# Layer norms of a streaming encoder: ScalarE takes mean and square, sums and residuals change places

### Which function is being tuned?

```python
x = layer_norm(ALPHA * x + 0.5 * swiglu(x, w_ffn1_in, w_ffn1_out), g[0], b[0])
x = layer_norm(ALPHA * x + mix, g[1], b[1])                  # pooling, latent attention, gated linear attention
x = layer_norm(ALPHA * x + memory_attend(x, mem_k, mem_v, mem_w_q, mem_w_o), g[2], b[2])
x = layer_norm(ALPHA * x + 0.5 * swiglu(x, w_ffn2_in, w_ffn2_out), g[3], b[3])

def layer_norm(x, g, b):
    mu = mean(x, -1); var = mean(square(x - mu), -1)
    return (x - mu) * rsqrt(var + EPS) * g + b
```

### What was edited?

- The mean and its square are made by ScalarE from PSUM (`means`), no longer by VectorE; VectorE's head of a half is a subtraction and a clamp, and then waits for the mean.
- TensorE makes the last sums of the first half ahead of the second half of group 6, not behind its first two tiles; VectorE forms the residual of group 6 ahead of the split of the sums.
- The residuals of groups 6 and 7 in the second half come after chunk 3 in VectorE's loop (were after chunk 2), their squares after chunk 3 in ScalarE's (were after chunk 2).
- The conversion of the next projection's chunk 3 comes after ScalarE's chunk 2 (was after chunk 3).
- ScalarE's table is loaded at the start of the projection, and three semaphores of small stores become one, so that each wait is for all seven stores of a layer.

```diff
@@ TensorE
             def second_half(l, i, parts):
-                for g, (j, tiles) in enumerate(parts):
-                    if g == 0:
-                        part(l, j, of(1, tiles[:2]))
-                        norm_last(l, i, 0)
-                        tiles = tiles[2:]
+                norm_last(l, i, 0)
+                for j, tiles in parts:
                     part(l, j, of(1, tiles), w_used[j % SLOTS])
@@ ScalarE
+                    def means(h):
+                        act.wait_ge(S["st_s"], 2 * n + h + 1)
+                        f(YS[:, hs(h)], PS[:, 4 + h, 0:TH], ACT.Square, scale=1.0 / D).then_inc(S["moments"], 1)
+                        f(MEAN[:, hs(h)], PS[:, 4 + h, 0:TH], ACT.Copy, scale=1.0 / D).then_inc(S["moments"], 1)
...
-                    act.preload_act_table_set("natural_log_exp_and_others")
                     square_last(j, 0)
+                    means(0)
                     rstd(0)
                     for c in range(KC):
                         chunk(0, c)
-                        if c == 2:
+                        if c == 2 and not last:
+                            hi_to(c0 + 3)
+                        if c == 3:
                             square_last(j, 1)
-                        if c == 3 and not last:
-                            hi_to(c0 + 3)
+                        if c == 5:
+                            means(1)
                         if c == 6:
                             rstd(1)
...
                 def proj_out(l, c0, n):
                     most = L * CHUNKS - 1 - l * CHUNKS
+                    act.preload_act_table_set("natural_log_exp_and_others")
...
-                act.wait_ge(S["st_pool"], (l + 1) * 64)
-                act.wait_ge(S["st_ck"], (l + 1) * 32)
+                act.wait_ge(S["st_small"], (l + 1) * 112)
@@ VectorE
                 def head(h):
-                    ve.wait_ge(S["st_s"], 2 * n + h + 1)
-                    settle(ve)
-                    ve.tensor_scalar(MEAN[:, hs(h)], PS[:, 4 + h, 0:TH], 1.0 / D, None, ALU.mult)
-                    ve.drain()
-                    tt(YS[:, hs(h)], MEAN[:, hs(h)], MEAN[:, hs(h)], ALU.mult)
                     ve.wait_ge(S["st_q"], 2 * n + h + 1)
+                    ve.wait_ge(S["moments"], 2 * (2 * n + h) + 1)
                     settle(ve)
                     ve.drain()
-                    stt(RSTD[:, hs(h)], PS[:, 6 + h, 0:TH], 1.0 / D, YS[:, hs(h)], ALU.mult,
-                        ALU.subtract).then_inc(S["st_rd"], 1)
+                    stt(RSTD[:, hs(h)], PS[:, 6 + h, 0:TH], 1.0 / D, YS[:, hs(h)], ALU.mult, ALU.subtract)
                     ve.drain()
                     ve.tensor_scalar(RSTD[:, hs(h)], RSTD[:, hs(h)], 0.0, EPS / ALPHA ** 2, ALU.max, ALU.add).then_inc(S["var"], 1)
+                    ve.wait_ge(S["moments"], 2 * (2 * n + h) + 2)
+                    settle(ve)
+                    ve.drain().then_inc(S["st_rd"], 1)
...
                 ve.drain().then_inc(S["sums_ok"], 1)
+                residual_last(0, 0)
                 ve.wait_ge(S["sums_hi"], n + 1)
                 settle(ve)
                 tt(SUMS_[:, 0:2 * T], LN_[:, 0:2 * T], SUMS_[:, 2 * T:4 * T].bitcast(F32),
                    ALU.subtract).then_inc(S["stats_ready"], 1)
-                residual_last(0)
+                residual_last(0, 1)
                 head(0)
...
-                    if g == 2:
-                        residual_last(1)
+                    if g == 3:
+                        residual_last(1, 0)
+                        residual_last(1, 1)
```

More of the change, by code:

```diff
@@ L324, in build @@
         names = ("const_in small_in x_in0 x_in1 x_in2 x_in3 x_hi x_ready mem_in mem_hi mem_ready "
-                 "group_end h_ready ff_sum ff_hi ff_lo ff_mm ff_part ff_copy y_upd y_sq q_add sums_ok sums_hi stats_ready half_mm y_last sq_last st_s st_q st_rd var rstd ln_d y_fin "
+                 "group_end h_ready ff_sum ff_hi ff_lo ff_mm ff_part ff_copy y_upd y_sq q_add sums_ok sums_hi stats_ready half_mm y_last sq_last st_s st_q st_rd moments var rstd ln_d y_fin "
                  "caches_in gla_in pooled pool_mm pool_hi pool_lo kr_ready krp_ok krot_mm "
@@ L331, in build @@
                  "cmem_in mk_hi mk_lo cqh_mm cqh_hi cqh_ok cq_hi csc_mm cmx_ok cexp_ok cp_ok cpt_mm cpt_d cpv_mm cpv_hi cpv_lo "
-                 "st_pool st_ck st_kr st_gla st_mem st_y waited").split()
+                 "st_small st_gla st_mem st_y waited").split()
         S = {n: sem(n) for n in names}
@@ L1467, in _ @@
                 act.wait_ge(S["kr_ready"], l + 1)
-                act.dma_start(io["krope"][l], KR[64:96, 0:T]).then_inc(S["st_kr"], 16)
+                act.dma_start(io["krope"][l], KR[64:96, 0:T]).then_inc(S["st_small"], 16)
                 hi_to(win + 11)
@@ L1471, in _ @@
                 for c in (0, 1):
-                    act.dma_start(io["ckv"][l][:, c * T:(c + 1) * T], CK[:, c * NK:c * NK + T]).then_inc(S["st_ck"], 16)
+                    act.dma_start(io["ckv"][l][:, c * T:(c + 1) * T], CK[:, c * NK:c * NK + T]).then_inc(S["st_small"], 16)
                 act.wait_ge(S["caches_in"], (l + 1) * 96)
@@ L1478, in _ @@
                     act.dma_start(io["pool_p"][l][:, c * HIST:(c + 1) * HIST],
-                                  U[:, c * UW + NP_:c * UW + NP_ + HIST]).then_inc(S["st_pool"], 16)
+                                  U[:, c * UW + NP_:c * UW + NP_ + HIST]).then_inc(S["st_small"], 16)
                     act.dma_start(io["pool_s"][l][:, c * HIST:(c + 1) * HIST],
-                                  U[:, (c + 1) * UW - HIST:(c + 1) * UW]).then_inc(S["st_pool"], 16)
+                                  U[:, (c + 1) * UW - HIST:(c + 1) * UW]).then_inc(S["st_small"], 16)
                 act.wait_ge(*chunk_done(l, win + 9))
@@ L1769, in layer_norm, with residual_last @@
                 first = l * SPLITS[4] + SPLITS[i]
[L1771 to L1776, removed]
-                        settle(ve)
-                        y = Yf[:, ch(m, h)]
-                        stt(y, PS[:, 2 * pair(NAME[i], m)[0] + h, 0:TH], scale, y, ALU.mult, ALU.add).then_inc(S["y_last"], 1)
-                def head(h):
-                    ve.wait_ge(S["st_s"], 2 * n + h + 1)
-                    settle(ve)
-                    ve.tensor_scalar(MEAN[:, hs(h)], PS[:, 4 + h, 0:TH], 1.0 / D, None, ALU.mult)
-                    ve.drain()
-                    tt(YS[:, hs(h)], MEAN[:, hs(h)], MEAN[:, hs(h)], ALU.mult)
+                def residual_last(h, g):
+                    m = SPLIT[i][g]
+                    if h == 0:
+                        ve.wait_ge(S["half_mm"], first + g + 1)
+                    else:
+                        ve.wait_ge(*chunk_done(l, j0 + m))
+                    settle(ve)
+                    y = Yf[:, ch(m, h)]
+                    stt(y, PS[:, 2 * pair(NAME[i], m)[0] + h, 0:TH], scale, y, ALU.mult, ALU.add).then_inc(S["y_last"], 1)
+                def head(h):
                     ve.wait_ge(S["st_q"], 2 * n + h + 1)
+                    ve.wait_ge(S["moments"], 2 * (2 * n + h) + 1)
                     settle(ve)
                     ve.drain()
-                    stt(RSTD[:, hs(h)], PS[:, 6 + h, 0:TH], 1.0 / D, YS[:, hs(h)], ALU.mult,
-                        ALU.subtract).then_inc(S["st_rd"], 1)
+                    stt(RSTD[:, hs(h)], PS[:, 6 + h, 0:TH], 1.0 / D, YS[:, hs(h)], ALU.mult, ALU.subtract)
                     ve.drain()
                     ve.tensor_scalar(RSTD[:, hs(h)], RSTD[:, hs(h)], 0.0, EPS / ALPHA ** 2, ALU.max, ALU.add).then_inc(S["var"], 1)
+                    ve.wait_ge(S["moments"], 2 * (2 * n + h) + 2)
+                    settle(ve)
+                    ve.drain().then_inc(S["st_rd"], 1)
                 def sub(h, c):
@@ L2159, in _ @@
                     pool_out(c)
-                ve.wait_ge(S["st_ck"], (l + 1) * 32)
+                ve.wait_ge(S["st_small"], (l + 1) * 112)
                 settle(ve)
@@ L2249, in _ @@
                 queries(1)
-                ve.wait_ge(S["st_pool"], (l + 1) * 64)
+                ve.wait_ge(S["st_small"], (l + 1) * 112)
                 ve.wait_ge(S["v_mm"], l * 5 + 5)
@@ L2288, in _ @@
                 ve.drain().then_inc(S["kd_sub"], 1)
-                ve.wait_ge(S["st_kr"], (l + 1) * 16)
+                ve.wait_ge(S["st_small"], (l + 1) * 112)
                 ve.wait_ge(S["gv_mm"], l + 1)
```

### Where does the old version spend its time?

How to read it: one execution, slowest core, us unless ns; L and a number is a source line. 1 busy time by engine, 2 the same in 40 slices (tenths; PEclk the granted TensorE clock), 3 DMA queues, 4 the chain that set the end, 5 groups by cost and what they waited for, 6 DMA issues and landing times.

```text
span 2770.7 us, 53831 instructions
## 1 busy us (share of the span) xinstructions
PE 2741.7 (99%) x21690; PEld 2647.3 (96%) x21690; DVE 1800.5 (65%) x2826; ACT 1160.6 (42%) x1800; POOL 543.2 (20%) x227
## 2 busy tenths in 40 slices
PE   8999999999999999999999999999999999999998
PEld 8999999799999899999999999987999998999997
DVE  6777665655436478777587776666554274777775
ACT  4343354522335353433454334544223353634343
POOL 0000133134372220000300001331443722100002
PEclk9999999999999999999999999999999999999999
DMA  4333322132362123333323332221323621233322
GB/s 158 104 93 92 100 86 87 31 92 87 93 213 76 46 82 94 93 99 92 92 88 99 92 99 92 82 84 40 90 88 100 206 69 54 80 97 92 93 99 71
DMA packets 75771, 257.95 MB, mean 93 GB/s; under 512 B 10704, under 2 KB 15696, under 8 KB 74256
## 3 DMA queue, kind: packets, MB, share of 16 engines
q1 hardware_dynamic: 68432, 240.66, 28.4%
q10 hardware_dynamic: 7104, 13.94, 1.4%
HBM read 246.70 MB, written 7.87 MB: 92 GB/s over the span
## 4 chain that ended last, share of the span: by engine, by line
PE 92%; DVE 3%; DVEq 2%; issue 1%; ACT 1%; DMA 0%; ACTq 0%; PEldq 0%
PE PS L487 91%; DVEq L1823 1%; DVE Y L1743 1%; PE PS L886 1%; ACT LNT L1246 0%; DVE O L1746 0%; PE PS L1184 0%; DVE XL L1743 0%; DVE LNT L1746 0%; DVEq L2215 0%; DVE P L2223 0%; DVE LNT L1784 0%; DVEq L2423 0%; DMA WR<-in_w 0%; ACTq L1540 0%
## 5 line engine op out<-in xcount | busy, mean ns | idle before, releaser
L477 POOL TENSOR_TENSOR WL<-WR,WH 128x1024 fp32r<-128x1024 f32 x223 | 543.0, 2447 | 2185.4 <-ACT WH L1246 2185.4
L487 PE MATMUL PS<-XH,WH 128*128 128x272 f32 x2464 | 598.1, 292 | 10.2 <-DVE XL L1743 9.6
L487 PE MATMUL PS<-XL,WH 128*128 128x272 f32 x2464 | 587.8, 289 | 0.0
L1246 ACT ACTIVATE WH<-WR 128x1024 fp32r<-128x1024 f32 x450 | 464.6, 1052 | 199.4 <-DMA WR<-in_w 169.2
L487 PEld LDWEIGHTS PS<-XH,WH 128*128 128x128 f32 x2464 | 425.2, 188 | 19.3 <-issue 9.8
L487 PEld LDWEIGHTS PS<-XL,WH 128*128 128x128 f32 x2464 | 426.2, 189 | 0.8 <-issue 0.5
L487 PE MATMUL PS<-XH,WL 128*128 128x272 f32 x2464 | 426.5, 288 | 0.0
L1246 ACT ACTIVATE LNT<-PS 128x272 f32<-128x272 f32 (+4 forms) x318 | 142.7, 454 | 568.3 <-PE PS L487 553.2
L487 PEld LDWEIGHTS PS<-XH,WL 128*128 128x128 f32 x2464 | 354.1, 188 | 0.4
L487 PE MATMUL PS<-HH,WH 128*128 128x272 f32 x1408 | 298.5, 289 | 0.0
L487 PE MATMUL PS<-HL,WH 128*128 128x272 f32 x1408 | 297.4, 288 | 0.0
(11 more groups left out here) (273 smaller groups left out, 5047.7 us busy)
## 6 DMA issues: line engine op xcount, KB each, us to landing
WR<-in_w SPq DMA_DIRECT2D x450, 512.0 KB, 3.7
MRAW<-in_mem ACTq DMA_DIRECT2D x2, 1024.0 KB, 5.0
MKs<-in_memk_in ACTq DMA_DIRECT2D x2, 1024.0 KB, 6.2
MVs<-in_memv_in ACTq DMA_DIRECT2D x2, 1024.0 KB, 9.9
out_mem_k<-MKp ACTq DMA_DIRECT2D x2, 1024.0 KB, 6.4
out_mem_v<-MVp ACTq DMA_DIRECT2D x2, 1024.0 KB, 8.6
out_y<-Y SPq DMA_DIRECT2D x3, 544.0 KB, 3.0
Y<-in_x ACTq DMA_DIRECT2D x2, 544.0 KB, 7.0
```

Of the source, the lines that this page charges most:

```text
L477: pool.tensor_tensor(WL[s][:, :], WR[s][:, :], WH[s][:, :].bitcast(F32), ALU.subtract).then_inc(lo_ready[s], 1)
L487: return pe.matmul(out, lhsT, rhs, start=start, stop=stop, skip_group_check=True)
L1246: return act.activation(out, in_, func, **kw)
```

### What were the times without the change?

| | us |
|---|---|
| time, median of 3 runs (2773.28 to 2773.77) | 2773.53 |
| time of the profiled execution | 2772.52 |
| its span | 2770.7 |
| TensorE busy (matmul) | 2741.7 (99%) |
| VectorE busy | 1800.5 (65%) |
| ScalarE busy | 1160.6 (42%) |
| GpSimd busy | 543.2 (20%) |

### What was expected?

TensorE, busy 99% of the span, was taken to bound the kernel, so only its gaps and the tail could give time. The sum was 2773.5 + 7.7 - 1.3 = 2780 us, range 2768 to 2786.

### Faster or slower?

About level: a run takes 0.25% more time than it did.

The changed kernel took 2780.79 us (median of 11 runs, 2777.81 to 2781.5) against 2773.53 us before (11 runs, 2772.41 to 2774.23): the ratio is 1.0025, with a 95% interval of 1.0017 to 1.0033. It is slower by 7.3 us. The profiled execution took 2781.5 us, the longest of the 11.

A forecast was written before the change was run, and what follows sets the result against it.

The forecast's parts named there:

- That VectorE stands still while GpSimd runs: Inner norms: during GpSimd's 2.52 us weight-chunk subtraction VectorE stalls; two 0.4 us operations took 2.97 us together.
- The delay of chunk 3: Inner norms: GpSimd's earlier subtraction holds VectorE's low part of chunk 3, so TensorE starts it about 1.4 us later.
- The small gaps: TensorE's inner-norm waits: about 0.3 us for chunk 2's low part, 0.1 ahead of chunk 3, 0.25 at the second half.
- the prediction's best case: VectorE forms chunk 3's low part before GpSimd starts; inner gaps close, 0.6 us in seven norms; 2768 us; faster 0.12.
- the gap put at 0.25 us: Inner norms: TensorE's gap placed at the second half, 0.25 us, which the change was to save.
- The loss in an inner norm: Each of seven inner norms: chunk 3's delay less the 0.25 us saved, about 1.1 us lost, 7.7 us in all.
- The first root: Seven inner norms: the first half's reciprocal root comes 0.9 us sooner, through VectorE's shorter head and earlier sums.
- The tail: Last norm, without a conversion: the second root, and the kernel's end with it, come 1.3 us sooner.

### Why was the prediction right, and where its steps missed?

**The main cause.** The change made ScalarE convert the next projection's weight chunk 3 ahead of activation chunk 3, where it used to come behind it. That started GpSimd's subtraction on this weight chunk 1.8 to 2.2 us sooner (in the third norm 4.86 us after the issue of the chunk's load, 6.70 before), and while GpSimd ran, VectorE could not go on to the low part of activation chunk 3, for which TensorE waited: 1.67 to 2.07 us of idle time in each of seven norms. Put back alone, in the changed kernel, the conversion took the time from 2780.79 to 2765.45 us, 15.3 us. Made early alone, in the kernel before, it cost 16.9 us (2790.23 us). And with the early conversion kept but GpSimd made to wait for the low part of chunk 3, the kernel took 2767.02 us. The first two runs show that this one move made the loss, the third that it acts through GpSimd and not through ScalarE's own 1.06 us.

**That VectorE stands still while GpSimd runs** was read from one row of before, two operations of 0.4 us that took 2.97 us. It held: 3.02 us in the third norm of the changed kernel, and 2.97 us where the hold does no harm. The Trainium skill, in SBUF — State Buffer, section Who interferes with whom, has a VectorE instruction with two SBUF inputs contend with a GpSimd instruction that reads SBUF. All these operations are of that kind, and the trace agrees, with 2.97 to 3.02 us for work of 0.79 us.

**The delay of chunk 3** was forecast as 1.4 us: load landed, ScalarE's conversion, GpSimd's subtraction, then VectorE's low part. Counted from the load's issue, TensorE started chunk 3 1.2 to 1.4 us later than before in six of the seven norms, so mechanism and size were met there. In the third norm it started 1.78 us later (8.29 against 6.51 us), as VectorE's head began late there (3.60 us after the norm's first sum matmul, 3.23 us in the fourth) and one more operation was left between the hold and the low part.

**The small gaps** were put too low, at 0.6 us in each norm. With only the conversion put back, the change gained 7.8 us (2773.29 to 2765.45), where the prediction's best case, all gaps closed and a shorter tail, made 5.5 us; the inner stretches shrank by 0.4 to 1.2 us, mostly 0.9. The late start of the first matmul is not the whole cost of a wait: the second starts 0.23 us after the first, where 0.125 us is the step, and ahead of chunk 2 and at the gap put at 0.25 us this 0.1 us was left out. The latter gap, in the third norm of before:

```profile
1014.63 0.29 PE L487 MATMUL PS<-XH,WL 128*128 128x272 f32 x1
1015.01 0.39 PE L487 MATMUL PS<-XH,WH 128*128 128x272 f32 x1
1015.24 0.29 PE L487 MATMUL PS<-XL,WH 128*128 128x272 f32 x1
```

The prediction put it at the second half; by the count of matmuls it is ahead of chunk 6 of the first half, whose low part VectorE formed (at 1014.52) only behind the second head.

**The loss in an inner norm** was forecast as 1.1 us. From the sums of one norm to those of the next, four of the seven stretches lost 0.73 to 1.07 us. Two lost 1.52 and 1.83 us, of which 0.5 and 0.8 us came in a later projection. In the remaining one, behind the longest wait, the granted clock fell to its lower level (0.50), and it lost 3.06 us. The forecast had no term for the clock, none for the later projection, and none for the late head.

**The first root** was to come 0.9 us sooner; after the sums it came 0.76 to 0.81 us sooner in six norms and 0.44 us in the third. **The tail** was to end 1.3 us sooner and did by 1.39 us. With only the conversion put back it is as short, and with only the conversion early it is as long as before, so the other parts of the change shortened it; which of them was not separated.

The sum of the forecast was +6.4 us and the measured one +7.3 us (2780.79 against 2773.53). That they lie so close is in part luck. In the profiled execution the inner norms lost 10.2 us where 7.7 was forecast: the two late stretches and the norm with the late head and the fallen clock added some 3.3 us that were not foreseen, and the other losses were a little smaller than 1.1 us each. This execution was the longest of 11; how often the clock fell in the others is not on record.

### What carries over to other kernels?

Before an operation is moved to an earlier place, look at what its result sets off on other engines: here 1 us of ScalarE's work cost nearly nothing, but it released GpSimd, and GpSimd held VectorE just ahead of what TensorE needed next. The hold cost TensorE nothing where it still had work that did not need the held result (in the third norm before, from 1007.17 to 1011.25); one chunk earlier it cost 1.7 to 2.1 us of waiting. A change with several parts should be timed part by part: the rest of this one was worth 7.8 us, and one line of it took 15.3 us away.

### What did the runs show beside?

The granted clock fell to its lower level behind some waits and not behind others of nearly the same length. In the kernel with only the conversion early, the idle time was 1.83 to 1.85 us in all seven norms; the clock fell in four of them, and these cost some 1.7 us more than the others. In the changed kernel it fell once in seven norms, behind the one wait of 2.07 us, where the others were 1.67 to 1.71 us. Behind such a fall matmuls started 0.23 us apart, at full clock 0.125 us. The runs do not tell what decides it.
